# A 31-tap convolution shared by four engines: the order of copies, sums, sigmoid and turns, and the split of the taps

## The edit

Within a tile ScalarE now copies the product, writes the first three tap products of that same tile, makes the diagonals of the next tile, takes the next tile's sigmoid with the two high halves around it, and then writes the remaining tap products. Before, the tap products of a tile came one turn later, behind the copy of the next tile's product. GpSimd adds a tile's products in the tile's own turn, with both low halves ahead of them. TensorE turns block c - 3 between the two products of tile c, instead of block c - 2 at the end of the turn, and joins the sums of tile 6 ahead of the taps of tile 7. The taps are shared out anew: TensorE has 27 instead of 39, GpSimd 68 instead of 65 (the first of each tile is written and not added), VectorE 153 instead of 144; VectorE's places for the next glu and for the last sum within its taps follow.

```diff
--- before.py
+++ after.py
@@ -87,10 +87,10 @@
 B_DOWN1 = B_UP1 + N_UP
 N_PIECES = B_DOWN1 + 3 * KT
 B_UP, B_DOWN = (B_UP0, B_UP1), (B_DOWN0, B_DOWN1)
-POOL_TAPS = [9] * (KT - 2) + [7, 4]
-PE_TAPS = [9, 4, 2, 2, 2, 2, 5, 13]
-JOIN_AT = [None, 16, 18, 18, 18, 18, 17, 11]
-NEXT_GLU_AT = [10, 13] + [15] * (KT - 4) + [14, None]
+POOL_TAPS = [9] * (KT - 2) + [8, 6]
+PE_TAPS = [4, 2, 2, 2, 2, 2, 4, 9]
+JOIN_AT = [None, 18, 18, 18, 18, 18, 17, 5]
+NEXT_GLU_AT = [14] + [15] * (KT - 3) + [15, None]
 V_TAPS = [TAPS - n - m for n, m in zip(POOL_TAPS, PE_TAPS)]
 PE_BEFORE = [sum(PE_TAPS[:c]) for c in range(KT + 1)]
 POOL_BEFORE = [sum(POOL_TAPS[:c]) for c in range(KT + 1)]
@@ -416,12 +416,8 @@
             pool.wait_ge(mask_landed, 16)
             for c in range(KT):
                 if c < KT - 1:
-                    low(2 * c + LEAD)
-                if c >= 1:
-                    add_taps(c - 1)
-                if c < KT - 1:
-                    low(2 * c + LEAD + 1)
-            add_taps(KT - 1)
+                    lows(2 * c + LEAD, 2 * c + LEAD + 2)
+                add_taps(c)
             low(B_PW2 + LEAD - 2)
 
             def one_over_deviation(ln):
@@ -760,15 +756,16 @@
                 else:
                     close_gate(c)
                     tile(G_PW1 + 2 * c, [(B_PW1 + 2 * c, 0, KT)], TG, x_at(0, TG), closed_first=True)
+                    if c >= 3:
+                        turn_in(0, c - 3)
                     tile(G_PW1 + 2 * c + 1, [(B_PW1 + 2 * c + 1, 0, KT)], TG, x_at(0, TG))
                 if c >= 2:
                     join_sums(c - 2)
                 if c >= 1:
                     conv_taps(c - 1)
-                if c >= 2:
-                    turn_in(0, c - 2)
+            turn_in(0, KT - 3)
+            join_sums(KT - 2)
             conv_taps(KT - 1)
-            join_sums(KT - 2)
             turn_in(0, KT - 2)
             join_sums(KT - 1)
             turn_in(0, KT - 1)
@@ -1044,10 +1041,10 @@
                 act.activation(glu[:, c % 2, :], bank[tile_bank[G_PW1 + 2 * c + 1]][:, 0:TG], ACT.Copy
                                ).then_inc(glu_kept, 1)
 
-            def tap_products(c):
+            def tap_products(c, first, end):
 
                 act.wait_ge(glu_kept, c + 1)
-                for j in range(POOL_TAPS[c]):
+                for j in range(first, min(end, POOL_TAPS[c])):
                     k, added = TAPS - POOL_TAPS[c] + j, POOL_BEFORE[c] - c + j
                     if j == 0:
                         if c >= 2:
@@ -1084,7 +1081,9 @@
             for p in range(2, LEAD):
                 high(p)
             act.wait_ge(tables_landed, 16)
-            for c in range(KT):
+
+            def sigmoid_of(c):
+
                 high(2 * c + LEAD)
                 act.wait_ge(w_used, 2 * c + 1)
                 if c >= 2:
@@ -1092,17 +1091,22 @@
                 act.activation(sig[:, c % 2, :], bank[tile_bank[G_PW1 + 2 * c]][:, 0:TG], ACT.Sigmoid, bias=col(C_BG + c)
                                ).then_inc(sig_ready, 1)
                 high(2 * c + 1 + LEAD)
-                diagonals(c)
+
+            diagonals(0)
+            sigmoid_of(0)
+            for c in range(KT):
                 keep_glu(c)
-                if c >= 1:
-                    tap_products(c - 1)
-                    bias_residual(c - 1)
+                tap_products(c, 0, 3)
+                if c + 1 < KT:
+                    diagonals(c + 1)
+                bias_residual(c)
+                if c + 1 < KT:
+                    sigmoid_of(c + 1)
                 if c >= 2:
                     keep_tokens(0, c - 2)
-            tap_products(KT - 1)
+                tap_products(c, 3, TAPS)
             load_table(ACT.Silu)
             keep_tokens(0, KT - 2)
-            bias_residual(KT - 1)
             keep_tokens(0, KT - 1)
             norm(0)
             projection(1, B_PW2)
```

## The computation

```python
# float32, 1024 prompt tokens and 256 of a second request, D_MODEL = 1024
def conformer_conv(x, w_pw1, b_pw1, w_dw, b_dw, g_n, b_n, w_pw2, b_pw2):
    h = x @ w_pw1 + b_pw1
    a, gate = jnp.split(h, 2, axis=-1)
    h = a * jax.nn.sigmoid(gate)
    h = depthwise_conv(h, w_dw, b_dw)          # 31 taps, centred, for each channel alone
    h = jax.nn.silu(layer_norm(h, g_n, b_n))
    return h @ w_pw2 + b_pw2

def encoder_trunk(x, ...):
    mix = conformer_conv(x, ...)               # layer 0; layer 1 has windowed attention here
    x = layer_norm(DEEPNORM_ALPHA * x + mix, ...)
    x = layer_norm(DEEPNORM_ALPHA * x + conv_ffn(x, ...), ...)
    ...
```

## The kernel as it stood

| | |
|---|---|
| median of 3 runs | 766.41 us (766.07 to 772.93) |
| profiled execution | 764.87 us, span of its slowest core 763.1 us |
| spans of the 8 cores | 759.6 to 763.1 us |
| busy over the span | TensorE 97%, VectorE 68%, ScalarE 54%, GpSimd 60% |
| granted clock of TensorE, slowest core | 0.989 |
| from 65 to 125 us (convolution), busy in each 15 us | TensorE 14.8, VectorE 12.7 to 14.1, ScalarE 9.7 to 11.4, GpSimd 13.0 to 14.0 |

### One profiled run, no edit

One profiled execution on the slowest core, in us unless ns is written; L12 is line 12 of the kernel. 1 busy time (PEld: TensorE's weight loads), 2 busy tenths in 40 slices (PEclk: granted clock), 3 DMA queues, 4 the chain that ended last, 5 costly groups with the idle time before them and its releaser, 6 DMA issues. The chain is left out here.

```text
span 763.1 us, 11434 instructions; the slowest of 8 cores (759.6 to 763.1 us)
## 1 busy us (share of the span) xinstructions
PE 739.8 (97%) x4182; PEld 668.0 (88%) x4182; DVE 515.4 (68%) x1043; ACT 408.9 (54%) x718; POOL 455.5 (60%) x298
## 2 busy tenths in 40 slices
PE   6999999899999999999999999999998899999996
PEld 4878877499999999999999999999667799999994
DVE  3468998693698888888882211156744678888664
ACT  4656777552254444444444322225665579888543
POOL 1588996575488777755536454548732556564641
PEclk9999999999999999999999999999999899999999
DMA  8521121023243333333333333346402457777771
GB/s 247 162 57 55 56 82 57 27 83 113 85 135 114 111 120 119 116 112 111 104 104 109 120 103 114 113 124 181 139 1 70 152 167 266 233 266 242 196 233 36
DMA packets 28248, 96.07 MB, mean 126 GB/s; under 512 B 3139, under 2 KB 5187, under 8 KB 28194
## 3 DMA queue, kind: packets, MB, share of 16 engines
q1 hardware_dynamic: 28050, 94.68, 40.0%
q0 software_dynamic: 144, 0.68, 0.3%
HBM read 94.67 MB, written 0.68 MB: 125 GB/s over the span
## 5 line engine op out<-in xcount | busy, mean ns | idle before, releaser
L399 POOL TENSOR_TENSOR w_lo<-raw_pieces,w_hi 128x1024 fp32r<-128x1024 f32 (+1 forms) x140 | 331.8, 2374 | 240.1 <-ACT w_hi L884 239.7
L884 ACT ACTIVATE w_hi<-raw_pieces 128x1024 fp32r<-128x1024 f32 (+1 forms) x178 | 183.8, 1036 | 89.5 <-PE bank L557 55.2
L555 PE MATMUL bank<-x_hi_lo,w_hi 128*128 128x426 f32 (+1 forms) x456 | 165.2, 362 | 0.0
L556 PE MATMUL bank<-x_hi_lo,w_hi 128*128 128x426 f32 (+1 forms) x456 | 163.8, 359 | 0.0
L557 PE MATMUL bank<-x_hi_lo,w_lo 128*128 128x426 f32 (+1 forms) x456 | 163.7, 359 | 0.0
L560 PE MATMUL bank<-x_hi_lo,w_hi 128*128 128x332 f32 (+1 forms) x413 | 116.4, 353 | 1.1 <-DVE x_hi_lo L1576 1.1
L561 PE MATMUL bank<-x_hi_lo,w_lo 128*128 128x166 f32 (+1 forms) x413 | 100.6, 244 | 0.0
L555 PEld LDWEIGHTS bank<-x_hi_lo,w_hi 128*128 128x128 f32 x456 | 85.8, 188 | 5.2 <-issue 1.2
L557 PEld LDWEIGHTS bank<-x_hi_lo,w_lo 128*128 128x128 f32 x456 | 85.9, 188 | 4.5
L556 PEld LDWEIGHTS bank<-x_hi_lo,w_hi 128*128 128x128 f32 x456 | 85.9, 188 | 3.9
L560 PEld LDWEIGHTS bank<-x_hi_lo,w_hi 128*128 128x128 f32 x413 | 79.7, 193 | 3.1 <-DVE x_hi_lo L1576 1.7
(11 more groups left out here) (157 smaller groups left out, 1348.7 us busy)
## 6 DMA issues: line engine op xcount, KB each, us to landing
raw_pieces<-pieces SPq DMA_DIRECT2D x162, 512.0 KB, 3.6
raw_pieces<-pieces SPq DMA_DIRECT2D x16, 384.0 KB, 3.9
x_now<-x_t SPq DMA_DIRECT2D x8, 227.0 KB, 10.6
dist_sb<-distance SPq DMA_DIRECT2D x1, 884.5 KB
y_t<-x_now SPq DMA_DIRECT2D x8, 83.0 KB, 2.6
tables_sb<-tables POOLq DMA_DIRECT2D x1, 432.5 KB, 9.7
mask_sb<-token_mask POOLq DMA_DIRECT2D x1, 227.0 KB, 8.7
```

The source lines that it names most:

```text
L399: pool.tensor_tensor(WL[:, p % RING, 0:n], raw[:, p % RAW, 0:n], WH[:, p % RING, 0:n].bitcast(F32), ALU.subtract).then_inc(w_lo[False], 1)
L555: pe.matmul(out, wh, x[:, 0], start=first, stop=False)
L556: pe.matmul(out, wh, x[:, 1], start=False, stop=False)
L884: act.activation(WH[:, p % RING, 0:n], raw[:, p % RAW, 0:n], ACT.Copy).then_inc(w_hi, 1)
```

## Timing with the edit

Change in run time: -1.1%.

The changed kernel takes 758.34 us (median of 4 runs, 756.57 to 758.88) against 766.36 us before (now four runs too): a ratio of 0.9891, 95% interval 0.9874 to 0.9908, so 8.0 us or 1.1% less. Ratios leave out executions in which one die was slower at a lower clock, so they are not exactly the quotients of the medians. The spans of the eight cores were 759.6 to 763.1 us before and are 747.9 to 754.8 us now.

The account below looks back on a forecast made before the run. The prediction took TensorE to bound the convolution nearly alone, GpSimd close behind. A gain of 4.0 us up to the last product's copy and 3.4 us behind it, 7.4 us together, gave about 759.3 us, range 755.5 to 763.5.

Parts of the forecast that it names:

- GpSimd's two low halves and eight sums, 14.55 us, set the period from tile 4 on: Convolution, middle tiles: GpSimd's 9.79 us of sums plus 4.76 us of low halves set the period, 0.4 us above TensorE's 14.09.
- GpSimd's sums of tile 0 end near 40.5 us: Convolution, tile 0: GpSimd's sums start near 29 and end near 40.5 us, some 7 us earlier than 47.6 before.
- ScalarE copies the last tile's product near 125.3 us, 4.0 us sooner: Convolution, last tile: its product is copied near 125.3 instead of 129.3 us, a gain of 4.0 us.
- The lead that the forecast gave TensorE at tile 3: Convolution, tiles 1 to 3: TensorE leads and is about 3.3 us ahead, from five fewer taps in tile 0.
- Behind that copy 9.7 us of VectorE's taps, 1.7 us of statistics and 0.6 us of the last sum, 3.4 us less than before: Convolution's end: nine taps on TensorE beside 16 on VectorE; block ready near 137.3 instead of 144.70 us, 3.4 us more gained.
- The 0.4 us wait around the turn of a block on TensorE goes: Convolution, TensorE: turning blocks in mid-tile removes the 0.4 us wait around the turn.
- The rival, that ScalarE holds six products behind a sigmoid and leaves GpSimd idle some 2 us in each of seven tiles (about 774 us): Convolution: in-order ScalarE's sigmoid waits for the next tile, idling GpSimd; about 774 us; slower by over 1% had 0.08.
- The chances, 0.40 for faster by over 1% and 0.52 for within 1%: Whole kernel, 1% being 7.7 us: faster by over 1% 0.40, within 1% 0.52, slower by over 1% 0.08.

## Afterwards

### Why the prediction was right, and where a term was off

**The forecast** was 759.3 us, from a fall of 7.4 us: 4.0 us up to the copy of the last product and 3.4 us behind it. The kernel took 758.34 us, 8.0 us less. The main cause is that GpSimd's sums start with their own tile, at 28.6 instead of 37.8 us, together with a split of the taps that keeps TensorE early enough in the first tiles to let them run on and short in the last; neither half does it. From the first glu (VectorE's product of value and sigmoid) to the last sum of the last tile the convolution took 118.7 us before and 110.5 us after. With the new order alone it took 116.2 us (ratio of times 0.9981), with the new split alone 121.6 us (ratio 1.0063): -2.5 and +2.9 us apart, -8.2 us together. What joining the sums of tile 6 ahead of the taps of tile 7 brings was not run by itself; with it VectorE's last sum of tile 6 waited 0.16 instead of 4.67 us.

**GpSimd's two low halves and eight sums, 14.55 us, set the period from tile 4 on:** right. GpSimd repeats every 14.45 to 14.49 us without a wait, and the glus of VectorE come 13.25 and 13.69 us apart up to tile 3 and 14.41 to 14.47 us from there. With one of its sums left out of each of five tiles the period fell to 13.70 us and the stage by 3.4 us; with a TensorE tap left out instead it stayed at 14.46 us and the stage fell by 0.2 us. TensorE looks 97% busy in both kernels, and its own row did not say that it had 0.76 us to spare per tile. The period of each engine's repeated group, and which of them shows no wait, said it. That alone is not enough, though: in the kernel before GpSimd already repeated every 14.44 to 14.55 us without a wait from 80 us on, while TensorE's tiles lasted 14.09 us, and it held the others only at tile 7, when the slack between them was used up.

**GpSimd's sums of tile 0 end near 40.5 us:** they ended at 39.8 us. That ScalarE runs its instructions in program order was the ground for this step: the changed kernel's copy of tile 1's product stood behind tile 0's products, and VectorE waited 0.31 to 0.52 us for the copy in each of tiles 1 to 6. The Trainium skill, "PSUM — Partial Sum Buffer", section "Engine vs sequencer instructions", says that the queues of ScalarE, VectorE and GpSimd are strict first in, first out; the trace agrees, with products and copies in program order at every tile.

**ScalarE copies the last tile's product near 125.3 us, 4.0 us sooner:** the term was too small. The product was copied at 124.2 against 129.3 us, 5.0 us sooner. Two sizes in the step were high: tile 0's sums ended 0.7 us sooner than said, and the period was 0.06 to 0.10 us below the 14.55 us of the sum, 0.4 us over five tiles. The lead that the forecast gave TensorE at tile 3, 3.3 us from five fewer taps in tile 0, does not lead to 4.0 us when 0.4 us a tile is taken off it again. The measured lead at the glu of tile 3 was 5.0 us (37.0 against 41.9 us behind the first glu), as tile 1 has two taps fewer as well, and GpSimd's longer period took 1.0 us of it back by tile 7. What set the time of the copy was GpSimd's chain and not that lead.

**Behind that copy 9.7 us of VectorE's taps, 1.7 us of statistics and 0.6 us of the last sum, 3.4 us less than before:** right; the block was ready 12.1 us after that copy (136.3 us), against 15.4 us before. Nine taps on TensorE, 6.57 us, now end at 133.7 us, ahead of VectorE's at 134.3 us, where 13 taps of 9.52 us used to hold the end of the stage.

**The 0.4 us wait around the turn of a block on TensorE goes:** it went and brought nothing. The sum had not counted it. With the turn back at the end of TensorE's turn the kernel had the same stage (110.4 us) and ratio (0.9893).

**The rival, that ScalarE holds six products behind a sigmoid and leaves GpSimd idle some 2 us in each of seven tiles (about 774 us):** the mechanism is real but cost 1.60 us in tile 0 and 0.38 us in tile 6. With the old split it cost 2.18, 1.84, 0.88 and 1.56 us in tiles 0, 1, 2 and 6. The opposite place is worse: with the sigmoid behind all products the kernel took 767.76 us, slower than before (ratio 1.0033), with a period of 14.88 us on GpSimd, a second tile that came 4.0 us late and later ones that took 0.4 to 1.7 us more each.

**The chances, 0.40 for faster by over 1% and 0.52 for within 1%:** the ratio of 0.9891 has an interval from 0.9874 to 0.9908, which lies across that line.

### What to carry to other kernels

Where several engines pass work around in a ring, ask of each how long its repeated group is and whether it waits within it; the one with the longest group and no wait sets the period once the slack between it and the others is used up, whatever the busy shares say, and from then on the others' savings turn into waits. Such an engine is helped by starting its first piece sooner, and in-order queues decide that: put what a starved engine needs next ahead of what throttles you, but not ahead of so much that you wait for a third engine. Moving work off one engine and reordering another can each be worth little or be a loss, and pay only together, as here; try them together before dropping one.

### What the runs showed of the hardware

In the kernel with the new split alone, in the old order, TensorE's granted clock fell after its waits. Stretches of 5 us on core 7 show this (columns: stretch, length and busy time of TensorE, weight loads, VectorE, ScalarE and GpSimd, each with the number of instructions, then granted clock, DMA share, GB/s):

```profile
130.00:135.00 5.00, 2.19 (x7) 0.84 (x5) 0.00 (x0) 3.66 (x7) 4.43 (x5) 1.00 0.01 2
135.00:140.00 5.00, 3.66 (x8) 1.40 (x8) 1.79 (x4) 3.18 (x6) 4.13 (x5) 0.66 0.00 0
140.00:145.00 5.00, 1.20 (x2) 0.30 (x2) 5.00 (x10) 2.24 (x4) 3.63 (x3) 0.71 0.00 0
145.00:150.00 5.00, 4.16 (x10) 1.91 (x11) 3.40 (x16) 0.26 (x1) 0.00 (x0) 0.50 0.37 105
150.00:155.00 5.00, 5.00 (x23) 2.36 (x22) 3.58 (x15) 1.33 (x4) 1.04 (x1) 0.76 0.00 0
155.00:160.00 5.00, 4.42 (x32) 3.72 (x31) 4.34 (x13) 4.95 (x9) 0.38 (x1) 1.00 0.00 0
```

TensorE waited 2.90 us for GpSimd up to 135.1 us and 2.00 and 2.39 us more ahead of its next joins. The granted clock, a mean over each stretch, fell to 0.66 and 0.71 and in 145 to 150 us to 0.50, the lower of its two levels (1.2 instead of 2.4 GHz), and was back at 1.00 from 155 us on. A join of two float32 matmuls at 135.1 us took 1.60 us instead of 0.87 to 0.98 us, and the first product behind the normalisation came 10.1 us after the last sum instead of 8.5 us. A wait on GpSimd so cost a second time, after it had ended; in the changed kernel the clock stayed at 1.00 through these stretches. With the sigmoid behind all products it fell too, to 0.71 in 130 to 135 us, with a wait of 4.50 us on TensorE that ended at 132.5 us. The Trainium skill, "TensorE: Matmul & The Clock Gate", section "What's actually happening", describes a gate that halves the clock of an idle TensorE; the trace agrees, with 0.50 in 145 to 150 us after TensorE had been busy for 1.20 us of the 5 us before.

GpSimd adds 128 x 424 float32 every 1.22 us here, where VectorE's last sum of the same shape takes 0.58 us, a factor of 2.1. The Trainium skill, "GPSIMD Engine Reference", section "3.1 Elementwise — side-by-side cycle accounting", gives 1.96 for such an addition at 2048 elements; the trace is near it, with a bank as one operand of VectorE's and ScalarE's handover in GpSimd's.
